# Moving the Gram product of the next head into the triangular inverse of this one

## The diff under test

Four things change. `amat` gets a second buffer (the room comes from `Pp`, which now lies over a part of `yb`, and from a smaller `sqj`). The Gram product of the next head moves into the inverse: tk behind p, kk between xb and xc, with the matching work of ScalarE and VectorE at the same places in their programs. The slots p and xb go away, a slot cr behind c21 is new, and the shares of the slots are dealt out anew. The decays of the head after next are computed two scan slots sooner.

```diff
-        G_SLOTS = ["ty", "p", "xa", "xb", "xc", "yt", "pb", "vn0", "su0"] + [...]
+        G_SLOTS = ["ty", "xa", "xc", "yt", "pb", "cr", "vn0", "su0"] + [...]
-        G_PACE = {"ty": 5, "p": 10, "xa": 10, "xb": 10, "xc": 10, "yt": 10, "pb": 37}
+        G_PACE = {"ty": 10, "xa": 15, "xc": 10, "yt": 10, "pb": 10, "cr": 27}
-        DIFF_AT, EXP_AT = ("vn3", "vn5"), ("su5", "su6", "su7")
+        DIFF_AT, EXP_AT = ("vn2", "vn4"), ("su4", "su5", "su6")
...
 TensorE, delta_round
+                if h + 1 < GH_N:
+                    gram_turned(h + 1)
+                if own:
+                    taken(f"p.{h}")
+                    by_halves(f"xa.{h}", ...)
+                fill(it, "xa")
+                if own:
+                    taken(f"xa.{h}")
+                    by_halves(f"xb.{h}", ...)
+                if h + 1 < GH_N:
+                    gram(h + 1)
+                if own:
+                    taken(f"xb.{h}")
+                    by_halves(f"xc.{h}", ...)
...
-                if own and h + 1 < GH_N:
-                    gram_turned(h + 1)
+                fill(it, "pb")
                 if own:
                     taken(f"pb.{h}")
                     hand(f"c21.{h}", ...)
-                if own and h + 1 < GH_N:
-                    gram(h + 1)
-                fill(it, "pb")
+                fill(it, "cr")
...
 ScalarE, delta_round
                 fill(it, "ty")
-                fill(it, "p")
-                if not own:
-                    gram(0)
-                    gram_root(0)
+                if h + 1 < GH_N:
+                    gram(h + 1)
+                    gram_root(h + 1)
                 fill(it, "xa")
...
 VectorE, delta_round
+                    give(f"xa.{h}", dve.tensor_tensor(Wx, X0, look(dve, f"xa.{h}"), ALU.subtract))
+                if h + 1 < GH_N:
+                    keys_decayed(h + 1, 0)
+                    keys_decayed(h + 1, 1)
+                fill(it, "xa")
                 if own:
+                    give(f"xb.{h}", dve.tensor_tensor(Wx, X0, look(dve, f"xb.{h}"), ALU.subtract))
+                if h + 1 < GH_N:
+                    gram(h + 1)
+                if own:
+                    give(f"xc.{h}", dve.tensor_tensor(X, X0, look(dve, f"xc.{h}"), ALU.subtract))
...
-                if own and h + 1 < GH_N:
-                    gram(h + 1)
...
 the transfer of amat, and VectorE's gram
-                    sp.dma_start(low_rows, by_chunk(amat)).then_inc(low_stored, 16)
+                    sp.dma_start(low_rows, by_chunk(amats[a % 2])).then_inc(low_stored, 16)
-                if a:
-                    freed(dve, f"pb.{a - 1}")
```

More of the change, by code:

```diff
@@ L228, in hybrid_step @@
         Y, vb = carve(T), carve(T)
-        X, Wx, Y0, Pp = (carve(NC * HALF) for _ in range(4))
+        X, Wx, Y0 = (carve(NC * HALF) for _ in range(3))
         p21 = Wx[0:HALF, :]
@@ L232, in hybrid_step @@
         Sst = [carve(P) for _ in range(2)]
+        amats = [carve(T)]
         assert cut[0] >= TABLES + TABLES_N
-        amat, sqj = carve(T), carve(T)
+        amats, sqj = [carve(T)] + amats, carve(P)
         kd = [carve(T) for _ in range(2)]
@@ L240, in hybrid_step @@
         qsum, osum, orec = (carve(1) for _ in range(3))
-        X0, inv_zeros = overlay("X0", "yb", 0, NC * HALF), overlay("inv_zeros", "yb", 0, T)
+        X0, Pp = (overlay(n, "yb", i * NC * HALF, NC * HALF) for i, n in enumerate(("X0", "Pp")))
+        inv_zeros = overlay("inv_zeros", "yb", 0, T)
         blk_a, blk_t, blk_p = (overlay(n, "yb", T + i * 2 * P, 2 * P)[0:HALF] for i, n in enumerate(("blk_a", "blk_t", "blk_p")))
@@ L424, in hybrid_step @@
             frees[slot] = unit
-        G_SLOTS = ["ty", "p", "xa", "xb", "xc", "yt", "pb", "vn0", "su0"] + [f"{n}{c}" for c in range(1, NC) for n in ("ks", "vn", "su")]
+        G_SLOTS = ["ty", "xa", "xc", "yt", "pb", "cr", "vn0", "su0"] + [f"{n}{c}" for c in range(1, NC) for n in ("ks", "vn", "su")]
         SLOT_N = len(G_SLOTS)
-        G_PACE = {"ty": 5, "p": 10, "xa": 10, "xb": 10, "xc": 10, "yt": 10, "pb": 37}
+        G_PACE = {"ty": 10, "xa": 15, "xc": 10, "yt": 10, "pb": 10, "cr": 27}
         SCAN_PACE = 10
-        DVE_ROOM = {"ty": 1, "p": 1, "xa": 1, "xb": 1, "xc": 2, "yt": 3, "pb": 1, "vn": 2, "ks": 1, "su": 1}
-        DIFF_AT, EXP_AT = ("vn3", "vn5"), ("su5", "su6", "su7")
+        DVE_ROOM = {"ty": 1, "xa": 1, "xc": 2, "yt": 3, "pb": 2, "cr": 2, "vn": 2, "ks": 1, "su": 1}
+        DIFF_AT, EXP_AT = ("vn2", "vn4"), ("su4", "su5", "su6")
         SPLIT_COST, OWN_COST = 32, 15
@@ L764, in delta_round @@
                 if own:
-                    k_, v_, q_, kd_ = kT[h % 3], vT[h % 2], qT[h % 3], kd[h % 2]
+                    k_, v_, q_, kd_, amat = kT[h % 3], vT[h % 2], qT[h % 3], kd[h % 2], amats[h % 2]
                     pe.wait_ge(x0_loaded, 32 * (h + 1))
@@ L777, in delta_round @@
                               lambda c, e: halves(Y0, c, e))
-                fill(it, "p")
-                if not own:
-                    gram_turned(0)
-                    gram(0)
[L782 to L790, removed]
+                if h + 1 < GH_N:
+                    gram_turned(h + 1)
+                if own:
+                    taken(f"p.{h}")
+                    by_halves(f"xa.{h}", lambda c, e: halves(Pp, c, e), lambda c, e: halves(X0, c, e))
+                fill(it, "xa")
+                if own:
+                    taken(f"xa.{h}")
+                    by_halves(f"xb.{h}", lambda c, e: halves(Pp, c, e), lambda c, e: halves(Wx, c, e))
+                if h + 1 < GH_N:
+                    gram(h + 1)
+                if own:
+                    taken(f"xb.{h}")
+                    by_halves(f"xc.{h}", lambda c, e: halves(Pp, c, e), lambda c, e: halves(Wx, c, e))
+                    pe.wait_ge(mixed, mix_no("q", h))
+                    hand(f"qk.{h}", lambda bk: [pe.matmul(bk[:, 0:P], cols(k_, NC - 1), q_, start=True, stop=True)])
+                    hand(f"tq.{h}", lambda bk: [pe.transpose(bk[:, 0:P], q_, ident[:, :])])
+                fill(it, "xc")
                 if own:
@@ L1301, in _, with squares @@
             act.drain().then_inc(phase_done, 1)
-            def squares(name, sums, n, at_=0):
+            def squares(name, sums, n, junk_):
                 bk = look(act, name)
                 for i in range(n):
-                    ins = act.activation(cols(sqj, at_ + i), cols(bk, i), ACT.Square, accum_out=sums[:, i:i + 1])
+                    ins = act.activation(cols(junk_, i), cols(bk, i), ACT.Square, accum_out=sums[:, i:i + 1])
                 return ins
@@ L1338, in gram @@
                 for j in range(2):
-                    squares(f"tk{j}.{a}", ksum[:, 4 * j:4 * j + 4], 4, 4 * j).then_inc(ksum_ready, 1)
+                    squares(f"tk{j}.{a}", ksum[:, 4 * j:4 * j + 4], 4, half(kd[a % 2], j).rearrange("p c i -> p (c i)")).then_inc(ksum_ready, 1)
             def gram_root(a):
@@ L1355, in delta_round @@
                 fill(it, "ty")
-                fill(it, "p")
-                if not own:
-                    gram(0)
-                    gram_root(0)
+                if h + 1 < GH_N:
+                    gram(h + 1)
+                    gram_root(h + 1)
                 fill(it, "xa")
-                fill(it, "xb")
                 if own:
@@ L1364, in delta_round @@
                         act.wait_ge(osum_ready, h)
-                    squares(f"tq.{h}", qsum, 1).then_inc(done(f"tq.{h}"), 1)
+                    squares(f"tq.{h}", qsum, 1, sqj).then_inc(done(f"tq.{h}"), 1)
                     freed(act, f"tq.{h}")
@@ L1380, in delta_round @@
                             bk[0:HALF, :].rearrange("p (c i) -> p c i", c=NC), -1.0).then_inc(done(f"c21.{h}"), 1)
-                if own and h + 1 < GH_N:
-                    gram_root(h + 1)
                 if it >= 1:
                     row_root(h - 1)
-                fill(it, "pb")
+                fill(it, "cr")
                 for c in range(NC):
@@ L1752, in fill, with keys_decayed @@
                     tap(u, r)
-            def gram(a):
[L1756 to L1760, removed]
+            def keys_decayed(a, j):
+                dko = ghv[:, 3, a, :]
+                dve.wait_ge(ksum_ready, 2 * a + 1 + j)
+                bk = four(look(dve, f"tk{j}.{a}"))
+                give(f"tk{j}.{a}", dve.tensor_tensor(half(kd[a % 2], j), bk, spread(dko[:, 4 * j:4 * j + 4]), ALU.mult))
+            def gram(a):
+                beta, bege = (ghv[:, r, a, :] for r in range(1, 3))
                 do(dve.tensor_scalar(krec, ksum, EPS, None, ALU.add))
@@ L1771, in gram @@
                         c = 4 * j + i
-                        ins = dve.scalar_tensor_tensor(out=cols(amat, c), in0=cols(bk, i), scalar=bk2[:, c:c + 1],
+                        ins = dve.scalar_tensor_tensor(out=cols(amats[a % 2], c), in0=cols(bk, i), scalar=bk2[:, c:c + 1],
                                                        in1=cols(dec1, c), op0=ALU.mult, op1=ALU.mult)
@@ L1794, in delta_round @@
```

(6 more changed lines are left out.)

## The program it belongs to

```python
A = jnp.where(strict, jnp.einsum('bnhid,bnhjd->bnhij', kb, k) * decay, 0.0)
rhs = jnp.concatenate([v * beta[..., None], kb * jnp.exp(gc)[..., None]], axis=-1)
sol = lax.linalg.triangular_solve(A + jnp.eye(C, dtype=A.dtype), rhs, left_side=True, lower=True)
...
def step(S, inp):
    qg_i, kd_i, u_i, w_i, aqk_i, dch_i = inp
    v_new = u_i - jnp.einsum('bhcd,bhde->bhce', w_i, S)
    o_i = jnp.einsum('bhcd,bhde->bhce', qg_i, S) + jnp.einsum('bhij,bhje->bhie', aqk_i, v_new)
    S = S * dch_i[..., None, None] + jnp.einsum('bhcd,bhce->bhde', kd_i, v_new)
    return S, o_i
```

## Where the time went without the edit

| what | value |
|---|---|
| time, median of 2 runs | 1229.04 us (1227.52 to 1230.55) |
| time of the profiled execution | 1233.43 us |
| its span on the slowest core (core 4) | 1231.6 us |
| spans of all cores | 1209.5 to 1231.6 us |
| PE (TensorE) busy | 1147.3 us (93%) |
| DVE (VectorE) busy | 588.2 us (48%) |
| ACT (ScalarE) busy | 419.7 us (34%) |
| POOL (GpSimd) busy | 188.1 us (15%) |
| chain that ended last, PE's share | 76% |
| chain that ended last, DMA's share | 6% |

### One profiled run, no edit

The page is one execution under the profiler, slowest core; times in us unless marked ns, Lnnn a source line. Parts: engine busy times, 40 slices in busy tenths (PEclk is TensorE's granted clock), DMA queues, the critical chain, the costliest instruction groups (busy, mean ns, idle before and its releaser), DMA issues.

```text
span 1231.6 us, 22893 instructions; the slowest of 8 cores (1209.5 to 1231.6 us)
## 1 busy us (share of the span) xinstructions
PE 1147.3 (93%) x9285; PEld 1090.8 (89%) x9285; DVE 588.2 (48%) x1300; ACT 419.7 (34%) x976; POOL 188.1 (15%) x332
## 2 busy tenths in 40 slices
PE   3988799999899996999999999999979999999997
PEld 2888698998898986889999999999968899899997
DVE  3465365666565651356586676766632411301001
ACT  6543344345343441243424434344252100221001
POOL 0143141331412302011021020111000000000000
PEclk9999899999999998999999999999979999989999
DMA  7227124224314236022312312222086289949992
GB/s 189 86 53 189 31 65 125 49 54 115 69 38 109 73 97 161 14 74 88 108 35 73 92 51 74 69 73 73 2 244 204 91 251 289 296 137 268 295 290 68
DMA packets 188398, 146.66 MB, mean 119 GB/s; under 512 B 32315, under 2 KB 184620, under 8 KB 188166
## 3 DMA queue, kind: packets, MB, share of 16 engines
q1 hardware_dynamic: 121618, 97.97, 28.2%
q10 hardware_dynamic: 66676, 47.22, 14.2%
HBM read 135.83 MB, written 9.40 MB: 118 GB/s over the span
## 4 chain that ended last, share of the span: by engine, by line
PE 76%; DVE 8%; DMA 6%; ACT 5%; POOL 2%; issue 2%; SPq 0%; ACTq 0%; DVEq 0%; POOLq 0%
PE psum L997 12%; PE psum L590 10%; PE psum L592 10%; PE psum L591 10%; PE psum L610 5%; PE psum L1071 5%; PE psum L754 4%; PE psum L909 2%; PE psum L878 2%; PE psum L915 2%; DMA d_low<-arena 2%; DMA X<-d_inv 2%; DMA blk_a<-d_low 1%; DVE arena L1772 1%; ACT arena L1309 1%
## 5 line engine op out<-in xcount | busy, mean ns | idle before, releaser
L590 PE MATMUL psum<-xh,wh 128*128 128x346 f32 x960 | 329.9, 344 | 4.8 <-DVE arena L1740 4.5
L591 PE MATMUL psum<-xl,wh 128*128 128x346 f32 x960 | 309.3, 322 | 0.0
L592 PE MATMUL psum<-xh,wl 128*128 128x346 f32 x960 | 309.3, 322 | 0.0
L590 PEld LDWEIGHTS psum<-xh,wh 128*128 128x128 f32 x960 | 182.5, 190 | 6.9 <-issue 5.5
L591 PEld LDWEIGHTS psum<-xl,wh 128*128 128x128 f32 x960 | 182.5, 190 | 0.4
L592 PEld LDWEIGHTS psum<-xh,wl 128*128 128x128 f32 x960 | 181.9, 189 | 0.0
L2134 POOL TENSOR_TENSOR wl<-slab,wh 128x1024 fp32r<-128x1024 f32 x40 | 95.7, 2392 | 553.3 <-ACT wh L1142 553.1
L1587 DVE SCALAR_TENSOR_TENSOR arena<-psum,ct,arena 128x342 f32<-128x342 f32 (+2 forms) x243 | 132.3, 547 | 93.2 <-ACT arena L1173 85.9
L1135 ACT ACTIVATE arena<-psum 128x128 f32<-128x128 f32 (+8 forms) x134 | 52.9, 402 | 166.4 <-PE psum L824 91.8
L1173 ACT ACTIVATE arena<-psum,ct 128x342 f32<-128x342 f32 (+2 forms) x134 | 81.9, 612 | 76.0 <-PE psum L592 74.6
L997 PE MATMUL psum<-arena,pair 128*128 128x129 f32 x896 | 104.0, 279 | 0.3 <-ACTq L1543 0.3
(11 more groups left out here) (373 smaller groups left out, 1551.5 us busy)
## 6 DMA issues: line engine op xcount, KB each, us to landing
pair<-in_w_in ACTq DMA_DIRECT2D x26, 1024.0 KB, 5.8
slab<-in_w_in ACTq DMA_DIRECT2D x38, 512.0 KB, 4.2
pair<-in_w_ff_up SPq DMA_DIRECT2D x16, 1024.0 KB, 7.5
pair<-in_w_ff_down SPq DMA_DIRECT2D x16, 1024.0 KB, 8.9
pair<-in_w_ssm_up SPq DMA_DIRECT2D x8, 1024.0 KB, 7.9
arena<-in_x_rows SPq DMA_DIRECT2D x8, 512.0 KB, 10.3
arena<-d_gc SPq DMA_DIRECT2D x8, 512.0 KB, 7.1
d_low<-arena SPq DMA_DIRECT2D x8, 512.0 KB, 4.0
```

Of the source, the lines that this page charges most:

```text
L590: pe.matmul(out, w_hi, x_hi, start=(k == 0), stop=False)
L591: pe.matmul(out, w_hi, x_lo, start=False, stop=False)
L592: mm = pe.matmul(out, w_lo, x_hi, start=False, stop=(k == KT - 1))
```

## On the chip

New time over old: 1.0201, so slower.

The changed kernel took 1264.26 us in the median of 11 executions (1247.55 to 1362.7), the kernel before 1231.22 us in 10 executions beside it (1227.52 to 1244.44). The ratio is 1.0201, with a 95% interval of 1.0152 to 1.025: slower beyond the noise, though whether by more than 2% is not decided. In some executions cores run for long stretches at a lower granted clock, 0.81, most of all on the chip of the last two experiments, so the ratios leave the most disturbed executions out (this one compares the means of six executions after and nine before, 1256.3 and 1231.5 us), and where too few are left, single rounds are compared from the trace.

The account below looks back on a forecast made before the run. The prediction took TensorE as the bound, busy 47.91 of a middle round's 48.90 us, with only its waits able to move. It set 18 us won against 19 us lost, 1 us longer: 1230 us, range 1219 to 1242.

Parts of the forecast that it names:

- 18 us won: Gain forecast on TensorE: two waits for X0 (8.3 and about 3 us), 2.5 us of clock, 4.2 us for transposed output.
- 19 us lost: Cost forecast: yt waiting about 2.5 us more in seven rounds, and xb waiting behind the decayed keys.
- the two terms of the loss, 17.5 and 2: 17.5 us for yt's longer wait over seven rounds; 2 us for xb waiting behind the decayed keys.
- the wait for X0: At a round's start, 18.9 us in three places; those ending rounds 6 (8.3 us) and 3 (about 3 us) should go.
- the wait behind round -1: Third wait for X0, about 7 us, forecast to stay because head 0's product is hardly moved there.
- the wait for the transposed output: TensorE's wait behind VectorE's Gram work, 4.2 us in six rounds, forecast to go.
- VectorE's work ahead of xc: Between the subtractions of xb and xc, 3.8 us of Gram work, forecast to make yt wait about 2.5 us more.
- The step that failed: During VectorE's 4.5 us, TensorE was given only xc, two small products and a short slot, about 2 us together.
- the sentence on the slower side: VectorE reaches the Gram work late behind ScalarE's squares and table loads; rounds lose 6 us, not 2.7; about 1253 us.
- 2.5 us back for it: Estimated clock gain without the long wait for X0: round 6 had a clock of 0.95, round 1 of 1.00.

Follow-up runs that it names:

- the last two experiments: Late-root kernel plus an early square root that nothing reads, 1253.51 to 1320.0 us; late-root kernel with the decays in their old slots, 1263.48 to 1332.27 us.

## Afterwards

### Why the prediction was wrong

The forecast was 1230 us, 1219 to 1242, no change: 18 us won, 19 us lost (the two terms of the loss, 17.5 and 2, add up to 19.5). The kernel became about 2% slower: 1264.26 us in the median against 1231.22, and 1.0201 in the ratio.

**The main cause.** The change moved the square root of the key norms away from the other square root of the round, so that ScalarE loads two more tables in each round from round 1 on (22 loads in rounds 0 to 5 against 12). The tanh that comes next loads its table (1.28 us) just ahead of ScalarE's move of pb out of PSUM, for which c21, the last product of the inverse, waits, and TensorE stands idle there for 1.6 us; behind that idle time TensorE's granted clock falls to 0.50 in many rounds. With that root alone put back late, and VectorE's two small operations on it, the kernel took 1234.13 us, 1.0048 times the kernel before (1.0022 to 1.0073) in place of 1.0201; with a root that nothing reads added again at the early place, a round went from 50.9 to 54.6 us. Over rounds 0 to 6 of one core, the early root is 16.3 of the 21.8 us lost (348.53 us before, 370.33 after, 354.07 with the root late). The loss in a middle round adds up like this ("late root" is that root put back; "old slots" are the scan slots of before):

| kernel | a middle round |
|---|---|
| before | 48.9 us |
| change, late root, decays in their old slots | 49.95 us |
| change, late root | 50.9 us |
| change as made, rounds at clock 1.00 | 52.4 us |
| change as made, mean of rounds 1 to 5 of core 6 | 53.3 us |

**Right, with some luck: the wait for X0 goes.** X0 is the inverse of the diagonal blocks of `amat`, with which a round begins. As forecast, two of its three waits on the slowest core went, 8.3 us at the end of round 6 and 3.1 us at the end of round 3, because `amat` is ready sooner. It was done 12.4 us into round 6 in place of 20.9 (core 6), 8.5 us sooner, close to the 9 us forecast. The forecast kept about 7 us of the wait behind round -1, the start-up round; that fell too on this core, from 7.5 to 1.8 us, and on core 6, from 6.2 to 1.6, where three of the transfers on the way (`amat` out, its blocks in, X0 in) took 15.2 us in place of 21.4 and VectorE's Gram work was done only 0.4 us sooner. That is luck: over the eight cores this wait was 1.3 to 7.5 us before and 0 to 6.5 us after, and with the late root the slowest core waited 8.1 us. The forecast was not wrong to keep it.

**Right: the wait for the transposed output goes**, from 4.2 us in six rounds to 0.3 us in all, since VectorE's Gram work no longer stands ahead of that output. With the root and VectorE's two small operations on it put back late it returns, 3.6 us in seven rounds, now behind ScalarE's table load and root.

**Wrong in size: VectorE's work ahead of xc.** Its 3.8 us came as forecast, but the product behind it, yt, waited 0.8 us in place of 2.5, and xb not at all in the middle rounds, where 2 us had been added over all. The step that failed gave TensorE only xc, two small products and a short slot, about 2 us, to do meanwhile: it left out the Gram product kk, 2.05 us, which now stands ahead of xc and runs on while VectorE has begun. This alone would have made the kernel faster than forecast, by an estimated 14 us (1.7 us in seven rounds, and the 2 us).

**The step that failed most: ScalarE was left out of the sum.** The cost was all put on VectorE. ScalarE's table loads stood only in the sentence on the slower side, as something that would make VectorE late, with 6 us a round and 1253 us. The loss of a round came near that (3.4 to 5.9 us in rounds 1 to 5 of core 6), but that is luck, as it came by another way: VectorE was not late, c21 waited for a move queued behind a tanh whose table had been put out. The Trainium skill, on its page "ScalarE: Activation LUTs", section "What ACT_TABLE_LOAD costs", gives about 1283 ns for the load and a drain of about 1380 ns more for every switch to another set; the trace agrees on the load (1283 ns in the mean), and shows no such drain here, since the load began 0.01 us after the move before it and the tanh 0.02 us after the load ended.

**The clock: the gain came, the loss was not seen.** The forecast gave 2.5 us back for it, and took TensorE's products as the same work afterwards, so that only waits could move. The 2.5 us came: before, TensorE worked at 0.50 for about 5 us behind the long wait for X0 that ends round 6 (489.6 to 494.7 us, core 4), and after it starts the next round at 1.00. But the time of the products moved too. In the kernel before, rounds 1 to 5 of core 6 ran at 1.00 with less than 1 us of waits inside each. After, the 1.6 us at c21 were followed in some rounds by 3.4 or 6.8 us at 0.50, in others by nothing, and the three kinds of rounds on core 6, 52.4, 53.5 and 54.8 us, have the same waits (3.6 us) and TensorE busy for 48.6, 49.7 and 51.0 us, against 47.9 before. With the root late, and the same products in the same order, rounds 1 to 5 ran at 1.00 on all eight cores.

**Not seen: the scan.** Its product ks waits for VectorE's update of the state, 1.2 us a round. Half of that came from the place of the decays: putting them back (on top of the late root) left 0.6 us and made the round 1 us shorter. Where the other half comes from was not tested.

What stays open: in the profiled execution the slowest core's span grew by 17.5 us (1231.6 to 1249.1), or 1.4%, partly through a long stretch at clock 0.81. Whether the change makes such stretches likelier was not tested, and some of the 1.0201 may come from them.

### What to carry to other kernels

When work moves to another place in the program, list what each engine's neighbours in order become, not only how long the moved work takes: the square root of the key norms beside another square root took ScalarE 0.30 us and no load of its own, and the same root between two tanhs cost two table loads and put a tanh's reload ahead of a move on the chain. The page "ScalarE: Activation LUTs" of the Trainium skill, section "Rules for kernel authors", says to group functions by their table set; here the trace gives the price of breaking a group, 2.4 us a round in the mean for the change as made (53.3 against 50.9 us) and 3.7 us for the root that nothing reads. In a stretch where TensorE is the bound, price a new wait higher than its own length, since the clock can fall behind it: in the rounds where it fell, that cost 1.1 or 2.4 us on top.

### What the hardware showed that was not expected

A wait of 1.58 us was enough for the clock to fall from 1.00 to 0.50 (from 2.4 to 1.2 GHz) behind it; the same wait in the next round left it at 1.00, and where a larger share of projections ahead of c21 had moved the wait behind it, the drop moved too. In the kernel before, a wait of 3.1 us for X0 on core 4 (332.7 to 335.75 us) left the clock at 1.00, so the length of the wait alone does not decide it.

A third value was granted too: core 4 of the profile after had 0.81 in nearly all stretches from about 102 to 260 us, with means of 0.79 in rounds 0 and 1, which took 57.3 and 57.5 us against 53.4 and 54.8 us on core 6. The Trainium skill, on the page "TensorE: Matmul & The Clock Gate", section "Part 1: The HAM clock gate", names a clock of 13/16 (81.2%) that a current limiter gives to a whole die under dense matmuls. The value agrees; but here only cores 4 and 5 had it, while cores 6 and 7 of the same die had means of 0.97 and 0.95 in round 0.
